# A convolution turned from channel rows to token rows, with its shifts fetched by DMA

### What is the reference?

```python
def short_conv(u, w):
    y = lax.conv_general_dilated(u, w[:, None, :].astype(u.dtype), window_strides=(1,),
                                 padding=[(DN_CONV - 1, 0)], ..., feature_group_count=c)
    return jax.nn.silu(y)                     # DN_CONV = 4 taps per channel
...
    bqkv = short_conv(bqkv, conv_w)
    bq, bk, bv = jnp.split(bqkv, 3, axis=-1)
    g = -jnp.exp(a_log) * jax.nn.softplus(balpha + dt_bias)
    beta = jax.nn.sigmoid(bbeta)
    o = gated_delta_rule(q, k, v, g, beta)    # q and k are normalized over a head's 128 channels
```

### What does the change do?

The convolution works on rows of tokens. The rows one token back are fetched by DMA from the rows in SBUF (`back1`), the two last taps are summed first (`ahead`) and fetched two tokens back (`back2`), and the taps come by DMA, repeated over the partitions, for each head. The second tile holds its tokens in reverse throughout, made so by writing the first transposes of x and of the merged rows backwards. Only q and k are transposed, behind the SiLU, at slot 26; v stays as it is. The sums of k's squares come from ScalarE and no longer from the diagonal of the products. The row sums of x for the second tile are turned by a matmul with `flip` at slot 12 of the first head. The decay blocks go from five to three, and the steps from the products on stand four slots later. In the diff below the convolution's old form is left out; it stands in the kernel above (`dn_step` of VectorE).

```diff
-S_DEC, S_TURN, S_CONV, S_SILU, S_KK = 16, 18, 20, 22, 24
+S_NAT, S_DEC, S_TAP, S_SHIFT, S_SUM, S_SILU, S_TURN, S_KK = 16, 16, 17, 20, 24, 25, 26, 28
 S_DEC_FIRST = 20
...
-SUB = {29: (0, 3), 30: (3, 5), 31: (5, 8), 32: (8, 10), 33: (10, 13), 34: (13, 15)}
-S_V = 34
-S_Y, S_XY, S_XT = [36, 40, 46], [38, 42, 48], 44
-S_Y0, S_R1, S_Y1, S_O, S_YT = 51, 53, 55, 57, 66
...
+SUB = {33: (0, 3), 34: (3, 5), 35: (5, 8), 36: (8, 10), 37: (10, 13), 38: (13, 15)}
+S_V = 38
+S_Y, S_XY, S_XT = [40, 44, 50], [42, 46, 52], 48
+S_Y0, S_R1, S_Y1, S_O, S_YT = 55, 57, 59, 61, 66
...
-        conv = sb("conv", [P, 3, SEQ])
-        convs = sb("convs", [P, 3 * SEQ])
-        baT = convs[0:4 * H, 2 * SEQ:3 * SEQ]
-        rows = convs[0:96, 0:P]
+        conv = sb("conv", [P, T, QKV])
+        back2 = sb("back2", [P, T, QKV])
+        taps = sb("taps", [P, 4, 3, P])
+        convs = sb("convs", [P, 4 * P])
...
+        back1 = mo_nat[:, :, 0:QKV]
+        ahead = kk[:, :, :].rearrange("p b n -> p (b n)").rearrange("p (t n) -> p t n", t=T)
...
+                    if j == (12 if first else 3):
+
+                        for back in range(4):
+                            sp.dma_start(taps[:, back, :, :], conv_w[back:back + 1, :].rearrange(
+                                "o (a w) -> o a w", a=3)[:, :, bass.ds(head_col, P)].to_broadcast([P, 3, P])
+                                         ).then_inc(taps_landed, 16)
+                    if j == 15:
+                        sp.wait_ge(dn_nat_ready, nat)
+                        for dst, src in ((back1[1:P, 0, :], dn_nat[0:P - 1, 0, 0:QKV]),
+                                         (back1[0:P - 1, 1, :], dn_nat[1:P, 1, 0:QKV]),
+                                         (back1[P - 1:P, 1, :], dn_nat[P - 1:P, 0, 0:QKV])):
+                            sp.dma_start(dst, src).then_inc(back1_landed, 16)
+                    if j == 16:
+                        sp.wait_ge(ahead_ready, ahead_done)
+                        for dst, src in ((back2[2:P, 0, :], ahead[0:P - 2, 0, :]),
+                                         (back2[0:P - 2, 1, :], ahead[2:P, 1, :]),
+                                         (back2[P - 2:P - 1, 1, :], ahead[P - 1:P, 0, :]),
+                                         (back2[P - 1:P, 1, :], ahead[P - 2:P - 1, 0, :])):
+                            sp.dma_start(dst, src).then_inc(back2_landed, 16)
...
-                    mm = pe.transpose(x_bank(k)[:, t * P:(t + 1) * P], x_sb[:, t, k * P:(k + 1) * P], ident[:, :])
+                    mm = pe.transpose(x_bank(k)[:, 0:P] if t == 0 else x_bank(k)[:, 2 * P - 1:P - 1:-1],
+                                      x_sb[:, t, k * P:(k + 1) * P], ident[:, :])
...
                 if s == S_TURN:
-                    pe.wait_ge(dn_nat_ready, T * h + T)
+                    pe.wait_ge(silu_ready, h + 1)
                     if not first:
                         pe.wait_ge(yb_ready, T * h)
-                    for p in range(3):
-                        for t in range(T):
-                            mm = pe.transpose(dn_ps[:, (p * T + t) * P:(p * T + t + 1) * P],
-                                              dn_nat[:, t, p * P:(p + 1) * P], ident[:, :])
+                    for i, (t, part) in enumerate(((0, 1), (0, 0), (1, 0), (1, 1))):
+                        mm = pe.transpose(B[:, i * P:(i + 1) * P], conv[:, t, part * P:(part + 1) * P], ident[:, :])
                     mm.then_inc(dn_turned, 1)
...
                 if s == S_KK:
-                    pe.wait_ge(convs_ready, 3 * (h + 1))
-                    pe.matmul(A, convs[:, 3 * P:4 * P], convs[:, 0:4 * P], start=True, stop=True)
-                    pe.matmul(B[:, 0:2 * P], convs[:, 2 * P:3 * P], convs[:, P:3 * P], start=True, stop=True).then_inc(kk_done, 1)
...
-                    for t in range(T):
-                        pe.transpose(C[:, t * P:(t + 1) * P], convs[:, (4 + t) * P:(5 + t) * P], ident[:, :])
...
-                    for t in range(T):
-                        mm = pe.transpose(E[:, t * P:(t + 1) * P], convs[:, t * P:(t + 1) * P], ident[:, :])
-                    mm.then_inc(nat_done, 1)
+                    pe.wait_ge(convs_ready, h + 1)
+                    pe.matmul(A, convs[:, 0:P], convs[:, :], start=True, stop=True)
+                    pe.matmul(B[:, 0:2 * P], convs[:, 3 * P:4 * P], convs[:, 2 * P:4 * P], start=True, stop=True).then_inc(kk_done, 1)
...
-                        if first and s == 5:
-                            pe.wait_ge(taps_landed, 16)
-                            pe.transpose(pj[1][:, 0, SEQ:SEQ + 96], rows[:, :], ident[0:96, 0:96]).then_inc(taps_turned, 1)
+                        if first and s == 2 * XU - 4:
+                            pe.wait_ge(const_made, 1)
+                            pe.wait_ge(x_squared, 1)
+                            pe.matmul(C[:, 384:385], flip[:, :], rx[:, 1:2], start=True, stop=True).then_inc(x_sums_turned, 1)
...
                 if s == S_SILU:
-                    act.wait_ge(conv_step, 12 * h + 12)
-                    if not first:
-                        act.wait_ge(nat_done, h)
-                    act.activation(convs[:, 0:2 * P], conv[:, 0, :], ACT.Silu).then_inc(convs_ready, 1)
-                    act.activation(convs[:, 2 * P:].rearrange("p (a n) -> p a n", n=P)[:, 0:4:3, :],
-                                   conv[:, 1:3, SEQ - 1:P - 1:-1], ACT.Silu).then_inc(convs_ready, 1)
-                    act.activation(convs[:, 3 * P:5 * P].rearrange("p (a n) -> p a n", n=P),
-                                   conv[:, 1:3, 0:P], ACT.Silu).then_inc(convs_ready, 1)
+                    act.wait_ge(conv_step, 6 * h + 6)
+                    act.activation(conv[:, :, :], conv[:, :, :], ACT.Silu).then_inc(silu_ready, 1)
                     if not first:
                         act.wait_ge(yb_ready, T * h)
                     act.activation(dn_z[:, :, :], dn_nat[:, :, 3 * P:4 * P], ACT.Silu).then_inc(dn_z_ready, 1)
-                if s == S_KK:
-                    act.wait_ge(nat_done, h + 1)
-                    if not first:
+                if s == S_TURN:
+                    act.wait_ge(dn_turned, h + 1)
+                    act.activation(convs[:, :], B, ACT.Copy).then_inc(convs_ready, 1)
+                    act.wait_ge(silu_ready, h + 1)
+                    if not first:
+                        act.wait_ge(norm_eps, h)
                         act.wait_ge(qn_ready, h)
-                    for t in range(T):
-                        act.activation(dn_nat[:, t, 0:P], E[:, t * P:(t + 1) * P], ACT.Square,
-                                       accum_out=ssq[:, t:t + 1]).then_inc(q_squared, 1)
+                    for sums, part, done in ((ssk, 1, k_squared), (ssq, 0, q_squared)):
+                        for t in range(T):
+                            act.activation(dn_nat[:, t, part * P:(part + 1) * P], conv[:, t, part * P:(part + 1) * P], ACT.Square,
+                                           accum_out=sums[:, t:t + 1]).then_inc(done, 1)
...
+            def row_means():
                 dve.wait_ge(x_squared_act, 1)
-                dve.tensor_scalar(rx[:, 2:4], rx[:, 0:2], 1.0 / D, EPS, ALU.mult, ALU.add).then_inc(rx_mean, 1)
+                dve.tensor_scalar(rx[:, 2:3], rx[:, 0:1], 1.0 / D, EPS, ALU.mult, ALU.add).then_inc(rx_mean, 1)
+                dve.wait_ge(x_sums_turned, 1)
+                dve.tensor_scalar(rx[:, 3:4], C[:, 384:385], 1.0 / D, EPS, ALU.mult, ALU.add).then_inc(rx_mean, 1)
...
+                def tap(back):
+                    return taps[:, 3 - back, :, :].rearrange("p a n -> p (a n)")[:, None, :].to_broadcast([P, T, QKV])
+
+                nat = dn_nat[:, :, 0:QKV]
+                if s == S_TAP:
+                    dve.wait_ge(dn_nat_ready, T * h + T)
+                    dve.wait_ge(taps_landed, 64 * h + 64)
+                    if not first:
+                        dve.wait_ge(dn_turned, h)
+                        dve.wait_ge(q_squared, T * h)
+                        dve.wait_ge(vb_ready, T * h)
+                        dve.wait_ge(o_done, h)
+                    dve.tensor_tensor(conv[:, :, :], nat, tap(0), ALU.mult).then_inc(conv_step, 1)
+                    dve.tensor_tensor(ahead, nat, tap(2), ALU.mult).then_inc(conv_step, 1)
+                if s == S_SHIFT:
+                    dve.wait_ge(back1_landed, 48 * h + 48)
+                    dve.wait_ge(back1_zero, h + 1)
+                    dve.wait_ge(conv_step, 6 * h + 2)
+                    dve.tensor_tensor(nat, back1, tap(3), ALU.mult).then_inc(conv_step, 1)
+                    dve.wait_ge(conv_step, 6 * h + 3)
+                    dve.tensor_tensor(ahead, ahead, nat, ALU.add).then_inc(ahead_ready, 1)
+                if s == S_SHIFT + 1:
+                    dve.wait_ge(ahead_ready, h + 1)
+                    dve.tensor_tensor(nat, back1, tap(1), ALU.mult).then_inc(conv_step, 1)
+                    dve.wait_ge(conv_step, 6 * h + 4)
```

(136 more changed lines are left out.)

44 lines of the change are left out of this document (17 added, 27 removed).

### Where does the old version spend its time?

One profiled execution on the slowest core, in us unless ns is written; L12 is line 12 of the kernel. 1 busy time (PEld: TensorE's weight loads), 2 busy tenths in 40 slices (PEclk: granted clock), 3 DMA queues, 4 the chain that ended last, 5 costly groups with the idle time before them and its releaser, 6 DMA issues.

```text
span 791.8 us, 12511 instructions
## 1 busy us (share of the span) xinstructions
PE 780.8 (99%) x3683; PEld 646.4 (82%) x3683; DVE 518.5 (65%) x1041; ACT 406.9 (51%) x617; POOL 101.8 (13%) x173
## 2 busy tenths in 40 slices
PE   8999999999999999999999999999999999999996
PEld 6888888888888888888888888888888888888884
DVE  5788559656955785587559646855785466765563
ACT  5764545545554645455455455554645654344440
POOL 7110201110101012010201110111102000001120
PEclk9999999999999999999999999999999999999998
DMA  9946664675666556746655565657455666577652
GB/s 248 255 124 185 186 185 148 165 207 154 187 170 164 164 177 169 205 133 192 186 159 176 173 188 140 188 156 210 138 183 173 192 191 187 174 263 270 194 162 107
DMA packets 181160, 143.08 MB, mean 181 GB/s; under 512 B 11024, under 2 KB 146192, under 8 KB 181008
## 3 DMA queue, kind: packets, MB, share of 16 engines
q1 hardware_dynamic: 180992, 142.52, 62.3%
q10 hardware_dynamic: 144, 0.26, 0.1%
HBM read 140.64 MB, written 2.11 MB: 180 GB/s over the span
## 4 chain that ended last, share of the span: by engine, by line
PE 95%; DVE 2%; issue 1%; DMA 1%; SPq 0%; ACT 0%; POOLq 0%; POOL 0%; DVEq 0%; ACTq 0%
PE pj L555 28%; PE pj L553 28%; PE pj L554 28%; PE dn_ps L605 1%; PE dn_ps L626 1%; PE pj L838 1%; PE pj L837 1%; PE pj L836 1%; PE dn_ps L631 1%; DMA w_raw<-in_w_in_dram 1%; PE dn_ps L592 1%; DVE conv L1216 0%; PE mo_ps L661 0%; PE mo_ps L668 0%; PE dn_ps L606 0%
## 5 line engine op out<-in xcount | busy, mean ns | idle before, releaser
L1087 DVE TENSOR_TENSOR w_lo<-w_raw,w_hi 128x1024 fp32r<-128x1024 f32 x251 | 308.7, 1236 | 177.3 <-ACT w_hi L852 176.3
L553 PE MATMUL pj<-w_hi,xt_hi 128*128 128x512 f32 x860 | 345.9, 402 | 0.9 <-DVE w_lo L1087 0.9
L555 PE MATMUL pj<-w_hi,xt_lo 128*128 128x512 f32 x860 | 336.4, 391 | 0.0
L554 PE MATMUL pj<-w_lo,xt_hi 128*128 128x512 f32 x860 | 335.2, 390 | 0.0
L852 ACT ACTIVATE w_hi<-w_raw 128x1024 fp32r<-128x1024 f32 x251 | 262.5, 1056 | 138.4 <-PE pj L555 126.5
L555 PEld LDWEIGHTS pj<-w_hi,xt_lo 128*128 128x128 f32 x860 | 161.4, 188 | 34.7
L553 PEld LDWEIGHTS pj<-w_hi,xt_hi 128*128 128x128 f32 x860 | 161.7, 188 | 32.3 <-ACT gate L996 1.2
L554 PEld LDWEIGHTS pj<-w_lo,xt_hi 128*128 128x128 f32 x860 | 161.9, 188 | 30.4
L941 ACT ACTIVATE ysb<-dn_ps 128x128 f32<-128x128 f32 x24 | 6.7, 278 | 89.1 <-PE dn_ps L626 89.1
L488 POOL TENSOR_TENSOR xo<-v,own 128x128 f32<-128x128 f32 x24 | 18.3, 764 | 180.6 <-DVE v L1297 100.4
L1279 DVE SCALAR_TENSOR_TENSOR xs<-lrep,xs 128x15 f32<-128x15 f32 (+14 forms) x240 | 35.6, 226 | 0.2 <-DVE xs L1279 0.2
(11 more groups left out here) (298 smaller groups left out, 733.9 us busy)
## 6 DMA issues: line engine op xcount, KB each, us to landing
w_raw<-in_w_in_dram SPq DMA_DIRECT2D x384, 256.0 KB, 3.1
w_raw<-in_w_out_dram SPq DMA_DIRECT2D x64, 256.0 KB, 3.7
w_raw<-in_w_branch_a_dram SPq DMA_DIRECT2D x32, 256.0 KB, 3.5
w_raw<-in_w_branch_b_dram SPq DMA_DIRECT2D x32, 256.0 KB, 3.6
gate<-in_x_dram SPq DMA_DIRECT2D x8, 256.0 KB, 5.4
gate<-in_x_dram SPq DMA_DIRECT2D x4, 512.0 KB, 7.2
gate<-in_final_norm_gain_dram SPq DMA_DIRECT2D x1, 1024.0 KB, 8.8
out_dram<-gate SPq DMA_DIRECT2D x4, 256.0 KB, 3.5
```

What stands on the lines that cost most here:

```text
L553: pe.matmul(bank[:, t, :], hi[:, k, tok], w_hi[:, slot, cs], start=(k == 0), stop=False)
L554: pe.matmul(bank[:, t, :], hi[:, k, tok], w_lo[:, slot, cs], start=False, stop=False)
L555: mm = pe.matmul(bank[:, t, :], lo[:, k, tok], w_hi[:, slot, cs], start=False, stop=(k == kt_all - 1))
L1087: dve.tensor_tensor(w_lo[:, slot, :], w_raw[:, slot, :], w_hi[:, slot, :].bitcast(F32), ALU.subtract).then_inc(lo_ready, 1)
```

### What were the times without the change?

| what | value |
|---|---|
| median of three runs | 793.47 us (793.4 to 794.4) |
| the profiled execution's own time | 793.47 us |
| its span | 791.8 us |
| TensorE matmuls busy | 780.8 us (99%) |
| VectorE busy | 518.5 us (65%) |
| ScalarE busy | 406.9 us (51%) |
| GpSimd busy | 101.8 us (13%) |
| DMA: moved, mean share of 16 engines | 143.08 MB, 62% |

### Did it help?

Run time went up by 21.1%.

The changed kernel takes 961.31 us (median of four runs, 957.97 to 962.36) against 793.5 us before: the ratio is 1.2106, 95% interval 1.2081 to 1.2131.

What follows compares the result with a forecast made beforehand. The prediction took TensorE to bound the kernel: 793.5 us, less 3.6 for transposes, plus 3.1 at the start, 2.0 in the first head and 1.5 in seven later heads, gave 796.5 us, range 790.5 to 801.

Steps and rivals of the forecast that it cites:

- the sum: Whole kernel: 793.5 - 3.6 + 3.1 + 2.0 + 1.5 = 796.5 us; slower by over 0.2% had chance 0.58.
- two round trips of DMA: Per head, between VectorE's seven operations (6.4 us, slots 17 to 24) and the SiLU; no duration given.
- TensorE's wait for the SiLU: At slot 26 of each head: 2 us in the first head, 1.5 us in all for the seven later heads.
- The wait at the start: First head, slots 12 to 13: TensorE waits 3.1 us for VectorE's squares before turning the second tile's row sums.
- The saving: Per head, six of ten transposes go from TensorE: net 0.45 us a head, 3.6 us over eight.

### Why was the prediction wrong?

The prediction was 796.5 us, slower, in a range of 790.5 to 801 us; measured were 961.3 us. The direction was right, the size was off by 165 us: what decided the time, the landing of a fetch, stands in the sum with nearly nothing, so the direction says little for the reasons given.

**The main cause: a fetch of 127 rows on one DMA engine.** The rows one token back are 127 rows of 1536 B per tile, fetched in one piece. In the trace after, the fetch occupies 0.07 of the sixteen engines at 24 GB/s, its 254 packets (both tiles) follow one another, most of them 65 ns long, and the rows are in 20 us after the issue. VectorE waits 16.4 us a head for them, the split of the next weights stands behind it in the program, and TensorE stops for 12.8 to 14.4 us in each head (106.2 us in all) and then runs at the lower clock for a while (granted 0.50, matmuls of 0.63 us instead of 0.39). With each of those fetches cut into 126 rows and 1 row, and nothing else changed, the kernel took 840.8 us: 120.5 of the 167.8 us lost. With the second fetch moved to 127 rows in turn (shifted by one token instead of two, so no longer the layer's convolution) it took 964.2 us, and VectorE's wait stood at the second fetch, 121.7 us. The Trainium skill, page "DMA: Bandwidth & Descriptors", section "Why a DMA increments its semaphore by 16 and not by 1", states that a DMA runs on the largest number of engines up to sixteen that divides the slowest dimension of both sides, and that 127 partitions run on one. Worked out from that rule, as an estimate, 126 rows run on 14. This case's traces agree for 127: a share of 0.07, and never more than two of the fetch's packets in flight. For 126 they show many engines but not their number: the packets of the change's own second fetch, two tokens back and 126 rows a tile, were through in 2.0 us, and it cost VectorE 0.29 us of waiting.

**The step that failed.** "In a later head I get the SiLU's end some 0.8 us ahead of TensorE if the first shift lands in time, behind it if it lands a microsecond late: 1.5 us in all for seven heads." So the forecast names two round trips of DMA, gives them no duration of their own, and lets the first be a microsecond late at most. It landed 20 us after its issue, and VectorE waited 16.4 us a head for it. The issues listed in the trace before have no piece of 127 rows (the weights, 256 KB each, landed in 3.1 us), so no row could price it; it wanted a bound of its own. The same step missed a second thing: the price of being late. VectorE's next split stands behind the operation that waits, so once the weights already split are used up (TensorE ran on for 6.5 us after VectorE had stopped), every further microsecond stops TensorE.

**The chain up to the SiLU was mis-sized even with a fast fetch.** TensorE's wait for the SiLU was priced at 1.5 us for seven heads and 2.0 for the first, 3.5 in all. In the changed kernel it was 17.2 us, on top of the stops; with the fetch cut it was 20.1 us, up to 3.4 us in a head. Part of what was missing is the time that SP spends on issuing: in the second head of the kernel with the cut fetch 6.5 us pass from the first issue to VectorE's use of the rows, 3.96 of them on issuing five pieces, and VectorE stands for 3.29. That kernel issues two pieces more than the change does, and fewer were not tried. Turning q and k two slots later brought that wait to 0.7 us and the time from 840.8 to 809.1 us; 10.1 us of that was TensorE's clock, which the prediction didn't price for any wait.

**The tap fetches weren't priced at all.** The prediction names the DMA of the shifts, not the 768 KB of taps that each head reloads through the queue of the weights. In the kernel with the cut fetch they held up a unit of weights by 5.6 us; VectorE's subtraction in the solve stood behind that unit's split, and TensorE waited 10.5 us for what follows it. With the taps fetched for the first head only, that wait was gone and the kernel took 821.8 us instead of 840.8. This shows the price and is no remedy, since the later heads then lack their own taps.

**The wait at the start was right:** TensorE would stand 3.1 us for the turned row sums; it stood 3.1 us. In the changed kernel that wait too was followed by a stretch at the lower clock (granted 0.50; the next matmuls of 256 columns lasted 0.41 us instead of 0.28), which wasn't in the sum.

**The saving was right within its size:** 0.45 us a head were forecast for the transposes. With cut fetches, taps fetched once and q and k turned later, the seven later heads took 513.0 us against 515.7, 0.39 us a head, with that kernel's small waits in it. What keeps that kernel at 796.8 us, 0.5% above before, is the first head, which ends 6.0 us later: 3.1 us of the wait for the row sums, 2.1 us of a wait for split weights, and clock. That it lies near the 796.5 us forecast doesn't confirm the sum: it is another kernel, without the later heads' taps and with the turning moved. How those 6 us would be won back was not tried.

### What carries over to other kernels?

Before a shifted copy is moved to DMA, look at its number of rows: a shift by one leaves 127, and one piece of 127 rows ran here at 24 GB/s, while 126 rows and one row by themselves landed some 2.5 us after their last issue, at the price of two more issues. A wait on an engine that is 55% busy can stop the one that bounds the kernel when the work that feeds it stands behind the wait in program order; how long it may last is set by what lies ready, here 6.5 us of split weights, not by the engine's idle time. Where the bounding engine is TensorE, a stop can be paid a second time: after each of the stops of 13 us here it came back at the lower clock, and in all TensorE was busy 26.4 us longer.

### What did the runs show of the hardware?

- One DMA engine moves packets of 1536 B from SBUF to SBUF in 65 ns each for the most part, 24 GB/s (share 0.07), and SP is held up too: its three issue instructions for the slow fetch ran from 144.33 to 156.26, and the next weights, behind them in its program, were issued at 156.90. With the fetch cut, five issues took 3.96 us.
- A fast issue isn't free either: those 3.96 us are 0.8 us a piece on SP.
- The taps are one row repeated over 128 partitions. In the kernel with the fetch cut into 126 and 1 rows, the stretch with the tap fetches in flight and a later one with weights (us; busy time and count of PE, PEld, DVE, ACT, POOL; granted clock, DMA share of 16 engines, GB/s):

```profile
104.00:106.00 2.00, 2.00 (x11) 1.69 (x10) 0.19 (x1) 0.28 (x1) 0.00 (x0) 1.00 0.98 83
108.00:110.00 2.00, 2.00 (x11) 1.64 (x10) 0.00 (x0) 0.00 (x0) 0.00 (x0) 1.00 1.00 298
```

  The engines are full in both stretches, at 83 GB/s and at 298. Both fetches move packets of 512 B; most last 27 ns, and in the slow stretch some last up to 1172 ns. Which fetch the slow ones belong to was not separated, but with the taps fetched once ScalarE's wait for these weights fell from 54.9 to 2.3 us.
- After a stop of 13.5 us TensorE's matmuls ran at the lower clock (granted 0.50, 0.63 us) before they came back to 0.39 us, and in the changed kernel after the 3.1 us at the start too (0.41 us); in the kernel with the fetch cut, the taps fetched once and q and k turned later, the same 3.1 us left the matmuls behind it at 0.28 us. Over the run after, the granted clock was 0.921.
